# Near mask in pieces of two rows, the first norm's sums from rows, meta rows in two passes

### Which function is being tuned?

```python
def rms_norm(x, g):
    y = x * rsqrt(mean(x * x, -1) + EPS)
    return y * g
...
for layer in (0, 1):
    x = x + 0.5 * swiglu(rms_norm(x, ffn1_norm[layer]), ...)
    x = x + mixer(rms_norm(x, mix_norm[layer]))      # "even", then "odd" (near bias + column mask)
    x = x + 0.5 * swiglu(rms_norm(x, ffn2_norm[layer]), ...)
x = rms_norm(x, final_norm)
...
h = concat(meta_tokens (16 rows), pad, x)            # the second block
proj = rms_norm_2(h, attn_norm) @ w_in               # for the 256 tokens and the 16 meta rows
h = h + concat(mla, diff, swa) @ w_out
h = h + (silu(hn @ w_gate) * (hn @ w_up)) @ w_down
return rms_norm_2(h, final_norm)[tokens only]
```

### Which lines change?

- The mask of a half of the near table is added in 14 pieces of two rows instead of in one instruction. The near table is built behind norm 2 (in the second FFN's time) instead of behind norm 0. The load of the query tables that stood behind it stays at norm 0.
- Norm 0: ACT squares the rows of x as loaded, with the sum accumulated in the instruction, and POOL makes the scale from them. The squares of the turned x, DVE's adds and PE's column sum of norm 0 are gone; POOL's loads of constants, which stand behind this scale, start when it is made. In the first FFN the split of block 5 stands behind the first tile's gate.
- Meta rows: the stationary operand holds hi, lo, lo, hi, and PE makes two passes (weights hi, weights lo) instead of three. ACT copies the two halves of 32 result rows crosswise into SBUF, and DVE adds the PSUM rows to them.
- Second mixer: the column sums of its norm a block later; some splits, copies of probabilities and latent steps reordered; one chunk in another bank.
- The last store is issued by ACT.

```diff
@@ norm_rstd (POOL)
+                if j == 0:
+                    pool.wait_ge(row_squares, TT)
+                    chain(nc.gpsimd.tensor_scalar(mean_sq[:, c:c + TT], sq_sum[:, c:c + TT], 1.0 / D, EPS, ALU.mult, ALU.add))
+                    power(rstd[:, c:c + TT], mean_sq[:, c:c + TT]).then_inc(rstd_ready, 1)
+                    return
...
@@ near_table (POOL)
-                pool.wait_ge(x_turned, 4)
-                pool.wait_ge(consts_loaded, 16 * N_CONSTS)
+                pool.wait_ge(x_updated, 4 * INDEX[2] + 4)
...
-                    mask = const_of("near")[:, None, :].broadcast_to([P, 4 * n_rows, GRID_W])
-                    nc.gpsimd.tensor_tensor(rows, rows, mask, ALU.add).then_inc(near_masked, 1)
-                    pool.wait_ge(near_masked, g + 1)
+                    mask = const_of("near")[:, None, :].broadcast_to([P, 2, GRID_W])
+                    for r in range(0, 4 * n_rows, 2):
+                        nc.gpsimd.tensor_tensor(rows[:, r:r + 2], rows[:, r:r + 2], mask, ALU.add).then_inc(near_masked, 1)
+                    pool.wait_ge(near_masked, 2 * n_rows * (g + 1))
...
                 if step == ("norm", 0):
                     load_constants()
                     axial_tables()
+                    query_tables()
+                    rows_rstd(meta_squares, 1, META, RSTD_COL[META_NORM], meta_rstd)
+                if step == ("norm", 2):
                     near_table()
-                    rows_rstd(meta_squares, 1, META, RSTD_COL[META_NORM], meta_rstd)
...
@@ norm (ACT)
                 if j == 0:
+                    c = RSTD_COL[0]
+                    for t in range(TT):
+                        act.wait_ge(x_loaded, 16 * TT)
+                        nc.scalar.activation(xn[:, t, :], x_rows[:, t, :], ACT.Square, accum_out=sq_sum[:, c + t:c + t + 1]).then_inc(row_squares, 1)
                     act.wait_ge(gain_ready, 1)
...
-                if j == 0:
-                    split_any(2)
-                    for b in range(4):
-                        nc.scalar.activation(x_sq[:, b, :], x_bank(b), ACT.Square).then_inc(squares, 1)
...
@@ second_mix (ACT); two more exchanges of 160 and 256 columns take the place of copies in the same way
+                act.wait_ge(block_used, n0 + 4)
+                exchange(M_DK, 512, y[:, 1, :]).then_inc(meta_exchanged, 1)
                 act.wait_ge(rstd_ready, INDEX[7] + 1)
-                act.wait_ge(block_used, n0 + 4)
...
-                nc.scalar.activation(mwork[0:MROWS, M_DK:M_DK + 512], y[0:MROWS, 1, :], ACT.Copy).then_inc(meta_ready, 1)
...
@@ the plan of DVE
-                    add_squares(j)
+                    if j > 0:
+                        add_squares(j)
...
@@ ffn (PE)
-                column_sums(j)
+                if j > 0:
+                    column_sums(j)
...
@@ second_rows (PE)
+                    if first == 0 and q == 3:
+                        column_sums(7)
+                    for kk in range(per):
+                        k = per * q + kk
+                        both = meta_t[:, k * 4 * META:k * 4 * META + MROWS]
                         for dst, fresh, c0 in metas:
-                            for i, (lhs, part) in enumerate(((hi, w_hi), (hi, w_lo), (lo, w_hi))):
-                                ins = nc.tensor.matmul(dst, lhs, part[:, s, kk * w + c0:kk * w + c0 + dst.shape[1]],
-                                                       start=(fresh and k == 0 and i == 0), stop=(k == KT - 1 and i == 2), skip_group_check=True)
+                            for i, part in enumerate((w_hi, w_lo)):
+                                ins = nc.tensor.matmul(dst, both, part[:, s, kk * w + c0:kk * w + c0 + dst.shape[1]],
+                                                       start=(fresh and k == 0 and i == 0), stop=(k == KT - 1 and i == 1), skip_group_check=True)
```

More of the change, by code:

```diff
@@ L60 @@
 CHUNK_BLOCK = [4, 5, 12, 13, 14]
-CHUNK_BANK = [1, 0, 0, 0, 1]
+CHUNK_BANK = [1, 0, 1, 0, 1]
 E_TMP1, E_TMP2, E_KDUP, E_SQ = 512, 640, 768, 1280
@@ L426, in build @@
         inner_squares, inner_added = sem("inner_squares"), sem("inner_added")
+        row_squares = sem("row_squares")
         sums_added, sums_made, mean_ready = sem("sums_added"), sem("sums_made"), sem("mean_ready")
-        last_squares, last_gained, low_ready, high_ready = sem("last_squares"), sem("last_gained"), sem("low_ready"), sem("high_ready")
+        last_squares, last_gained, low_ready, high_ready, low_stored = (
+            sem("last_squares"), sem("last_gained"), sem("low_ready"), sem("high_ready"), sem("low_stored"))
         rows_made, rows_copied, x_scaled = sem("rows_made"), sem("rows_copied"), sem("x_scaled")
@@ L439, in build @@
         meta_ready, job_done, job_copied = sem("meta_ready"), sem("job_done"), sem("job_copied")
+        meta_exchanged = sem("meta_exchanged")
         scores_ready, max_ready, exp_ready = sem("scores_ready"), sem("max_ready"), sem("exp_ready")
@@ L484, in build @@
         BIASES = {"odd": (0, 16), "second": (16, N_BIAS)}
+        COPY_BETWEEN = (5, 8)
         META_PROB = {un.u: j % 2 for j, units in enumerate(SECOND_PAIRS) for un in units if not un.diff}
@@ L611, in _ @@
             sp.dma_start(out[0, P:2 * P, 512:1024], xn[:, 1, 512:1024]).then_inc(stored, 16)
-            sp.wait_ge(low_ready, 1)
-            sp.dma_start(out[0, P:2 * P, 0:512], xn[:, 1, 0:512]).then_inc(stored, 16)
-            sp.wait_ge(stored, 16 * 3)
+            sp.wait_ge(stored, 16 * 2)
+            sp.wait_ge(low_stored, 16)
         @block.gpsimd
@@ L644, in norm_rstd @@
                 i, c = INDEX[j], RSTD_COL[j]
+                if j == 0:
[3 more added lines that the diff above has]
+                    return
                 if j == 7:
                     sum_inner_squares()
-                pool.wait_ge(mean_ready, i + 1)
+                pool.wait_ge(mean_ready, i)
                 if j == 7:
@@ L783, in near_table, with query_tables @@
                     rows = near_rows.rearrange("p h r c -> p (h r) c")
-                    mask = const_of("near")[:, None, :].broadcast_to([P, 4 * n_rows, GRID_W])
-                    nc.gpsimd.tensor_tensor(rows, rows, mask, ALU.add).then_inc(near_masked, 1)
-                    pool.wait_ge(near_masked, g + 1)
+                    mask = const_of("near")[:, None, :].broadcast_to([P, 2, GRID_W])
+                    for r in range(0, 4 * n_rows, 2):
+                        nc.gpsimd.tensor_tensor(rows[:, r:r + 2], rows[:, r:r + 2], mask, ALU.add).then_inc(near_masked, 1)
+                    pool.wait_ge(near_masked, 2 * n_rows * (g + 1))
                     for i in range(2):
                         pool.dma_start(heads[i], halves_of[i]).then_inc(near_stored, 16)
-                pool.wait_ge(near_stored, 64)
+            def query_tables():
+                pool.wait_ge(x_turned, 4)
+                pool.wait_ge(row_squares, TT)
                 pool.dma_start(q_turned, a["const"][:, N_CONST:N_CONST + N_TURNED]).then_inc(q_table_loaded, 16)
@@ L943, in meta_to_hi @@
                 for d in range(2):
-                    ins = nc.scalar.activation(meta_v[:, :, d, 0, :], src, ACT.Copy)
+                    ins = nc.scalar.activation(meta_v[:, :, d, d, :], src, ACT.Copy)
                 ins.then_inc(meta_hi, 1)
@@ L959, in final_norm @@
                 nc.scalar.activation(xn[:, 1, 0:512], xn[:, 1, 0:512], ACT.Copy, scale=rstd[:, c + 1:c + 2]).then_inc(low_ready, 1)
+                act.wait_ge(low_ready, 1)
+                act.dma_start(out[0, P:2 * P, 0:512], xn[:, 1, 0:512]).then_inc(low_stored, 16)
             def copy_half(n, b, w):
@@ L981, in ffn @@
                 copy_half(n0 + 1, 0, 1)
-                split_any(n0 + 5)
+                if n0:
+                    split_any(n0 + 5)
                 act.wait_ge(row_made, tile0 // FT + 1)
@@ L985, in ffn @@
                 tanh(tile0, 0)
+                if not n0:
+                    split_any(n0 + 5)
                 hidden_to_hi(tile0, None, 0)
@@ L1116, in latent_copy, with exchange @@
                 ins.then_inc(latent_copied, 1)
+            def exchange(c0, w, src):
+                nc.scalar.activation(mwork[32:MROWS, c0:c0 + w], src[0:32, :], ACT.Copy)
+                return nc.scalar.activation(mwork[0:32, c0:c0 + w], src[32:MROWS, :], ACT.Copy)
             def second_mix(n0):
@@ L1154, in second_mix @@
                         act.wait_ge(block_used, n0 + 10)
+                        exchange(M_CKV, 96, gu[:, 0, 1, 416:512])
+                        exchange(M_CKV + 96, 64, gu[:, 1, 1, 416:480]).then_inc(meta_exchanged, 1)
+                        act.wait_ge(meta_ready, 2)
                         for t in range(TT):
@@ L1157, in second_mix @@
                         ins.then_inc(proj_ready, 1)
-                        nc.scalar.activation(mwork[0:MROWS, M_CKV:M_CKV + 96], gu[0:MROWS, 0, 1, 416:512], ACT.Copy)
```

(83 more changed lines are left out.)

### Where does the old version spend its time?

One profiled execution on the slowest core, in us unless ns is written; L12 is line 12 of the kernel. 1 busy time (PEld: TensorE's weight loads), 2 busy tenths in 40 slices (PEclk: granted clock), 3 DMA queues, 4 the chain that ended last, 5 costly groups with the idle time before them and its releaser, 6 DMA issues.

```text
span 1302.6 us, 24400 instructions
## 1 busy us (share of the span) xinstructions
PE 1276.8 (98%) x8491; PEld 1139.2 (87%) x8491; DVE 996.7 (77%) x1864; ACT 733.9 (56%) x1327; POOL 128.8 (10%) x202
## 2 busy tenths in 40 slices
PE   7999999999999999999999999999999999999997
PEld 6989999789999998999989889999998968888886
DVE  6878778968877779777786769877776676877775
ACT  5545555766555556555565556555556554655553
POOL 3321002310000000000003202000005410000000
PEclk9999999999999999999999999999999999999999
DMA  9998655726766656666649537766657412666650
GB/s 262 267 248 267 188 186 149 174 78 197 211 185 186 192 162 197 191 192 187 185 144 260 178 102 233 214 186 192 190 156 175 141 46 81 198 191 189 183 175 33
DMA packets 295612, 233.57 MB, mean 179 GB/s; under 512 B 13180, under 2 KB 270532, under 8 KB 295552
## 3 DMA queue, kind: packets, MB, share of 16 engines
q1 hardware_dynamic: 288576, 214.07, 56.1%
q0 software_dynamic: 6688, 18.60, 5.8%
q10 hardware_dynamic: 288, 0.10, 0.0%
HBM read 229.79 MB, written 7.55 MB: 182 GB/s over the span
## 4 chain that ended last, share of the span: by engine, by line
PE 90%; DVE 4%; DMA 2%; ACT 2%; issue 1%; POOL 0%; POOLq 0%; ACTq 0%; DVEq 0%; SPq 0%
PE gu L2004 43%; PE y L2016 16%; PE y L2096 4%; PE gu L2385 4%; PE y L2058 3%; PE gu L2212 2%; PE y L2039 2%; PE gu L2181 2%; PE gu L2039 2%; DMA sb_w_raw<-in_ffn_w_gate 2%; PE gu L1971 1%; PE y L2423 1%; DVE sb_w_lo L1344 1%; PE gu L2400 1%; PE y L2412 1%
## 5 line engine op out<-in xcount | busy, mean ns | idle before, releaser
L2004 PE MATMUL gu<-sb_act_t,sb_w_hi 128*128 128x512 f32 x1680 | 589.2, 395 | 0.5 <-DVE sb_w_lo L1344 0.5
L1344 DVE TENSOR_TENSOR sb_w_lo<-sb_w_raw,sb_w_hi 128x1024 fp32r<-128x1024 f32 (+1 forms) x405 | 498.0, 1234 | 95.3 <-ACT sb_w_hi L900 89.3
L900 ACT ACTIVATE sb_w_hi<-sb_w_raw 128x1024 fp32r<-128x1024 f32 (+1 forms) x405 | 423.8, 1052 | 69.7 <-PE y L2016 30.9
L2004 PE MATMUL gu<-sb_act_t,sb_w_lo 128*128 128x256 f32 x1680 | 435.4, 280 | 0.0
L2004 PEld LDWEIGHTS gu<-sb_act_t,sb_w_hi 128*128 128x128 f32 x1680 | 308.1, 188 | 56.1 <-DVE sb_w_lo L1344 0.6
L2004 PEld LDWEIGHTS gu<-sb_act_t,sb_w_lo 128*128 128x128 f32 x1680 | 316.8, 189 | 14.9
L2016 PE MATMUL y<-sb_hid_t,sb_w_hi 128*128 128x256 f32 x1216 | 220.0, 281 | 3.1 <-DVE sb_hid_t L1498 3.1
L964 ACT ACTIVATE sb_work<-gu 128x256 f32<-128x256 f32 x220 | 83.7, 382 | 233.3 <-PE gu L2004 228.8
L2016 PEld LDWEIGHTS y<-sb_hid_t,sb_w_hi 128*128 128x128 f32 x1216 | 191.9, 189 | 6.8 <-DVE sb_w_lo L1344 3.4
L2016 PE MATMUL y<-sb_hid_t,sb_w_lo 128*128 128x256 f32 x608 | 170.9, 281 | 0.0
L1477 DVE TENSOR_TENSOR sb_work<-gu,sb_work 128x256 f32<-128x256 f32 x220 | 92.6, 423 | 95.9 <-ACT sb_work L964 95.8
(11 more groups left out here) (353 smaller groups left out, 1645.2 us busy)
## 6 DMA issues: line engine op xcount, KB each, us to landing
sb_w_raw<-in_ffn_w_gate SPq DMA_DIRECT2D x88, 512.0 KB, 3.9
sb_w_raw<-in_ffn_w_up SPq DMA_DIRECT2D x88, 512.0 KB, 3.9
sb_w_raw<-in_ffn_w_down SPq DMA_DIRECT2D x88, 512.0 KB, 3.8
sb_w_raw<-in_odd_w_qkv SPq DMA_DIRECT2D x24, 512.0 KB, 6.0
sb_w_raw<-in_w_gate SPq DMA_DIRECT2D x22, 512.0 KB, 3.9
sb_w_raw<-in_w_up SPq DMA_DIRECT2D x22, 512.0 KB, 3.9
sb_w_raw<-in_w_down SPq DMA_DIRECT2D x22, 512.0 KB, 3.6
sb_w_raw<-in_even_w_in SPq DMA_DIRECT2D x12, 512.0 KB, 3.8
```

The costliest lines, as they stand in the source:

```text
L900: nc.scalar.activation(w_hi[:, slot, 0:w], w_raw[:, slot, 0:w], ACT.Copy).then_inc(hi_done, 1)
L1344: nc.vector.tensor_tensor(w_lo[:, slot, 0:w], w_raw[:, slot, 0:w], w_hi[:, slot, 0:w].bitcast(F32), ALU.subtract).then_inc(lo_done, 1)
L2004: ins = nc.tensor.matmul(gu[:, b, w, 0:width], part[:, s, cols], act_t[:, k, 0:width], start=(k == 0 and i == 0), stop=(k == KT - 1 and i ...
```

### How long did it take before?

| what | value |
|---|---|
| median of 3 runs | 1301.82 us (1301.63 to 1303.07) |
| the profiled execution: its time, its span | 1304.67 us, 1302.6 us |
| PE busy | 1276.8 us (98%) |
| DVE, ACT, POOL busy | 996.7, 733.9, 128.8 us |
| mean granted clock | 0.995 |
| PE in the chain that ended last | 90% |

### Faster or slower?

The kernel needs nearly the same time, 0.34% less.

The change makes the kernel faster by less than half of what was forecast: 1296.84 us median of 20 runs (1294.66 to 1300.49) against 1301.74 us (20 runs, 1297.98 to 1304.43); the ratio is 0.9966, 95% interval 0.9956 to 0.9975. The profiled execution took 1299.99 us, its span is 1298.1 us.

What follows compares the result with a forecast made beforehand. The prediction took PE, busy for 1276.8 of 1302.6 us, to bound the kernel. Its terms, 3 + 4 + 3.5 + 0.5 = 11 us, gave 1290.8 us, range 1285.5 to 1296.5.

Steps and rivals of the forecast that it cites:

- the opening: Start of the first FFN: sums from rows remove PE's pause and the lowered clock behind it; 3 us gained.
- the mask: First FFN: small pieces give DVE its turn, against PE's 3.13 us wait and the clock's fall; 4 of 4.8 us counted.
- the meta rows: Second mixer: a third of the passes goes, 2.6 to 4.4 us of PE; 3.5 us counted.
- the rest: The store on ACT and the reordering: about 0.5 us gained.
- The price of the moved transfers: Second FFN, about 308 us: the moved near table's transfers crowd weights, so 4 us counted of the mask's 4.8.
- The forecast's way to end slower: Second FFN: moved near table delays several weight blocks by 5 us each, with clock falls; 1307 us; chance of slower 0.04.

### Why the direction was right and the size wrong

The forecast was 11 us faster, 1290.8 us (1285.5 to 1296.5): 3 us from the opening, 4 from the mask, 3.5 from the meta rows, 0.5 from the rest. Measured: 4.9 us, 1296.84 us, ratio 0.9966 (0.9956 to 0.9975). The marks used here are the starts of POOL's power for a norm: norm 1 comes at the end of the first FFN, norm 2 ahead of the second, norm 3 at its end, norm 5 at the start of the fourth, norm 8 at the start of the last. The third key pair is a mark of PE in the second mixer, between norm 5 and norm 8.

**The gain is about half the mask's in pieces and half the second mixer's, as far as the traces go; it fell short because the meta rows, the earlier start of the first FFN and the new place of the near table gave far less than counted.** At norm 3 the change was 4.0 us ahead of the first profile of the kernel before (489.13 against 493.15 us) and 1.4 us ahead of the fastest of three (490.50). The second mixer added 0.5 and 1.8 us at full clock, told below. That makes 3.7 to 6.3 us, around the 4.9 measured.

The part up to norm 3 is the mask's: the pieces alone, put on the kernel before, bring norm 3 to 488.93 us, and in these profiles the opening and the moved table together add nothing to that (489.13). With the mask in one instruction, a split of DVE that starts beside it takes 3.7 to 4.8 us instead of 1.23, and PE waits when it needs the result soon. In pieces the split takes 1.3 to 1.5 us. Now POOL waits in its turn: in the changed kernel three of the first 14 pieces took 1.44 us, the others 0.45 to 0.64. With all else changed and the mask in one piece again, the kernel took 1300.17 us, 3.3 more, and the second FFN 194.15 us instead of 188.85. Not all of these 5.3 us are the mask's: a weight block came 5.86 us late in that profile, and the split's own share is 2.5 us (3.79 against 1.30). The Trainium skill ("SBUF — State Buffer", "SBUF: two separate sides") says that a DVE instruction with two inputs in SBUF and a GpSimd instruction that reads SBUF need one port pair, and that whichever starts first has it for the whole instruction. The traces agree: the split of two SBUF inputs ended 1.1 us behind the mask's end (78.17 against 77.08 us). The clean time of the pieces alone stays open: 2.4 us between the medians, with an interval of the ratio of 0.9971 to 1.0005.

**The mask's term (4.8 us, counted as 4) was read from one execution at its worst.** That execution had a 3.13 us wait of PE and a fall of the clock to 0.59 behind it, priced at 1.6 us; the two make 4.7, not 4.8. It took 1304.67 us where the median is 1301.74. Of two more profiles of the same kernel one repeated this (2.92 us, 0.65); the other had a wait of 1.91 us, a full clock, and norm 1 at 210.43 instead of 213.16 us. Against that one the pieces alone won 1.6 us by norm 1 (208.88).

**The price of the moved transfers, 0.8 us in the sum, was 2.73 us.** The forecast saw that the near table would crowd the second FFN's weights and took 4 for 4.8. Norm 2 to norm 3 grew from 186.12 to 188.85 us; without the table it was 186.12 us again, and the kernel took 1293.97 us. The forecast's way to end slower, weight blocks late by 5 us each, came in part: ACT waited 4.59, 2.69 and 2.08 us for blocks, PE only 1.18 and 1.06 us, and the clock held. In two more profiles with the same second FFN, taken with added products in the second mixer, it took 190.05 and 187.80 us, and in the slower one PE waited 2.15 us and the clock fell. So the price was 1.7 to 3.9 us. The place may still be the better one: with the table at its old place, in pieces, the kernel took 1298.93 us, 2.1 us more, though its profile does not show where.

**The opening's 3 us did not stand by themselves.** The pause went as said: the first down product starts at 24.44 us instead of 27.79, at full clock. But a busy DMA (a share of 1.10 in the stretch behind it) stands there, and PE waits 1.24 us for a late block at 34.24 us; in four other profiles with the same opening and no table beside it this wait was 0 to 0.7 us. Alone on the kernel before, the opening made it slower, 1304.53 against 1299.89 us (1.0031, 1.0016 to 1.0045). Its profile shows the 3.7 us won given back by norm 1 (212.83 against 213.16 us), most of it in waits of PE, 0.41, 0.96 and the mask's 4.35 us, against one of 3.13 before. On top of the pieces it won nothing by norm 1 while the table stayed (209.24 against 208.88 us); with the table moved norm 1 came at 206.41 us (205.29 to 206.41 in five profiles), 2.5 us or more earlier, and the move cost 2.73 later. The forecast added these terms, though all of them draw on the same DMA time.

**The meta rows' 3.5 us failed at the words "ACT and DVE, which have room".** PE's products went as counted: of the stretch from norm 5 to the third key pair, 1.9, 1.1 and 0.85 us were saved in the three groups of columns. But 238.82 us became 238.31, a gain of 0.5 us. Waits of PE, 2.5 us in all where it had none there, took most of the rest. Behind the first group of columns PE reaches the norm's scale 1.9 us sooner, while the scale comes 1.6 us later, counted from the group's start; PE waits 1.18 us for it, and then 0.14 for ACT's scaled copies. Of these 1.6 us, 1.3 are one instruction of POOL in the chain to the scale: it took 1.49 us, where it took 0.19 before, and it ended 0.04 us behind a split of DVE. The timeline of the kernel before (first line) and of the changed one:

```profile
992.64 0.19 POOL L655 TENSOR_SCALAR sb_small<-sb_small 128x2 f32<-128x2 f32 x1
...
989.13 1.49 POOL L663 TENSOR_SCALAR sb_small<-sb_small 128x2 f32<-128x2 f32 x1
989.57 1.01 DVE L1371 TENSOR_TENSOR sb_w_lo<-sb_w_raw,sb_w_hi 128x832 fp32r<-128x832 f32 x1
```

By these rows DVE holds up POOL here, as POOL's mask held up DVE; no run moved the split by itself. With eight products put back in this group the instruction took 0.19 us again and the wait was gone. Behind the second group, ACT makes four crosswise copies and waits for DVE's adds ahead of the copies that free PE's bank (0.99 us). A wait of 0.21 us of the same kind follows the third. A third pass put back in all groups cost 2.6 us here, so the passes are worth that much of their 3.6 us of products; the new order with its crosswise copies, which no run takes apart, costs 2.1 of it again (240.90 against 238.82 us).

**The rest, counted as 0.5 us, was 1.8.** From the third key pair to norm 8 the old order took 76.74 us (kernel before with pieces) and the new one 74.98 (changed kernel with the table at its old place), both at full clock. No run takes the reordering apart, and the 1.3 us above the count come from no step of the forecast: that part was luck. In the changed kernel's own profile a fall of the clock to 0.50 hides it (77.93 us). The last store on ACT gave nothing: norm 8 to the end took 189.05 us before and 189.19 after.

### What carries over to other kernels?

Where an instruction of one engine holds up another engine, it costs by its own length and not by the busy time of the group: 10.05 us in pieces was cheaper than 4.08 us in one. Terms read from different stretches may only be added if they do not draw on the same transfers; an earlier start in front of a full DMA queue is waited for again. A saved product pays only if the chain that releases its reader also comes sooner, and a wait of a few us in one trace should be looked up in a second profile before it is counted in full.

### What did the runs show of the hardware that was not expected?

The same instructions in the second mixer ran at a full or at a lower clock from one execution to the next: twenty products took 4.63 us in some profiles and 5.73 in that of the changed kernel, and norm 7 to norm 8 took 118.90 us at full clock (table at its old place) and 121.84 in the changed kernel's profile, with PE busy for 145.86 us of the last 150 us up to norm 8 in both. Between the third key pair and norm 8 the clock fell in four of five profiles with the old second mixer and in two of six with the new one; whether the new order makes the fall rarer, and so has a further part in the gain, is not shown. The lateness of weight blocks differs too: the one beside the mask came 5.36, 4.40 and 4.44 us late in three profiles of the kernel before, which left its first FFN at 213.16, 212.98 and 210.43 us. Times of the kernel before spread over 6.5 us (1297.98 to 1304.43), more than the change is worth.
